# Issuing both halves of the input on ScalarE's DMA queue

**Profiler page.** The page is one execution under the profiler, slowest core; times in us unless marked ns, Lnnn a source line. Parts: engine busy times, 40 slices in busy tenths (PEclk is TensorE's granted clock), DMA queues, the critical chain, the costliest instruction groups (busy, mean ns, idle before and its releaser), DMA issues.

```text
span 626.9 us, 12071 instructions; the slowest of 8 cores (624.5 to 626.9 us)
## 1 busy us (share of the span) xinstructions
PE 613.7 (98%) x4014; PEld 572.8 (91%) x4014; DVE 355.9 (57%) x690; ACT 285.5 (46%) x534; POOL 138.6 (22%) x98
## 2 busy tenths in 40 slices
PE   7999989999999999999999999999999999999996
PEld 7898878888989999999989987789999999999995
DVE  3889755674337499999998885218310133334001
ACT  4754537654346577777657646234211211112111
POOL 4021311110005333333725763203001000000000
PEclk9999989999999999999999999999999999999999
DMA  8982672220636697878968876568758798898821
GB/s 243 334 229 46 152 251 69 67 71 2 185 101 157 201 279 210 238 215 213 285 218 246 221 212 193 177 198 265 236 173 268 217 302 267 259 269 268 263 81 39
DMA packets 37838, 124.15 MB, mean 198 GB/s; under 512 B 7089, under 2 KB 7489, under 8 KB 37762
## 3 DMA queue, kind: packets, MB, share of 16 engines
q1 hardware_dynamic: 37778, 123.38, 65.6%
HBM read 121.96 MB, written 1.40 MB: 197 GB/s over the span
## 4 chain that ended last, share of the span: by engine, by line
PE 88%; DVE 5%; issue 4%; ACT 1%; DMA 1%; DVEq 0%; POOL 0%; SPq 0%; ACTq 0%; POOLq 0%
PE banks L603 19%; PE banks L577 17%; PE banks L649 12%; PE banks L777 10%; PE banks L578 8%; PE banks L951 7%; PE banks L894 2%; PE banks L899 2%; PE banks L725 2%; DVE yy L1322 1%; PE banks L766 1%; DMA x<-xin 1%; PE banks L793 1%; PE banks L805 1%; PE banks L770 1%
## 5 line engine op out<-in xcount | busy, mean ns | idle before, releaser
L578 PE MATMUL banks<-h,wl 128*128 128x210 f32 (+1 forms) x352 | 91.3, 259 | 0.0
L577 PE MATMUL banks<-h,wh 128*128 128x420 f32 (+1 forms) x288 | 90.1, 375 | 0.8 <-DVE gate L1035 0.8
L603 PE MATMUL banks<-hf,raw 128*128 128x146 f32 x608 | 77.1, 287 | 0.0
L603 PEld LDWEIGHTS banks<-hf,raw 128*128 128x128 f32 x608 | 76.3, 189 | 0.0
L578 PEld LDWEIGHTS banks<-h,wl 128*128 128x128 f32 x352 | 67.1, 191 | 0.2 <-issue 0.2
L577 PEld LDWEIGHTS banks<-h,wh 128*128 128x128 f32 x288 | 54.1, 188 | 3.6 <-issue 1.4
L1688 ACT ACTIVATE banks<-apad,vec_s 128x210 f32<-128x210 f32 (+1 forms) x44 | 22.1, 501 | 67.4 <-DVE apad L1041 64.5
L577 PE MATMUL banks<-h,whx 128*128 128x420 f32 x160 | 49.0, 369 | 0.0
L777 PE MATMUL banks<-wfh,xth 128*128 128x512 f32 x112 | 45.5, 407 | 2.1 <-DVE xtl L1102 2.1
L993 DVE TENSOR_TENSOR wl<-raw,wh 128x1024 fp32r<-128x1024 f32 x27 | 41.4, 1548 | 6.7 <-ACT wh L1453 6.7
L603 PE MATMUL banks<-hf,rawx 128*128 128x146 f32 x352 | 45.0, 287 | 0.0
(11 more groups left out here) (259 smaller groups left out, 1351.7 us busy)
## 6 DMA issues: line engine op xcount, KB each, us to landing
raw<-w SPq DMA_DIRECT2D x136, 512.0 KB, 5.0
rawx<-w SPq DMA_DIRECT2D x64, 512.0 KB, 5.2
wfr<-w SPq DMA_DIRECT2D x8, 512.0 KB, 11.6
xt<-xpt SPq DMA_DIRECT2D x7, 512.0 KB, 7.2
xk<-xpk SPq DMA_DIRECT2D x7, 512.0 KB, 5.5
lng_s<-lng SPq DMA_DIRECT2D x2, 512.0 KB
lnb_s<-lnb SPq DMA_DIRECT2D x2, 512.0 KB
x<-xin SPq DMA_DIRECT2D x2, 452.0 KB, 7.4
```

What stands on the lines that cost most here:

```text
L577: pe.matmul(bank[:, 0:2 * T], hi, rhs, start=first, stop=skip, skip_group_check=skip)
L578: return pe.matmul(bank[:, 0:T], lo, rhs[:, 0, :], start=False, stop=last or skip, skip_group_check=skip)
L603: mm = pe.matmul(bank[:, 0:T1], raw_unit(u)[:, k * P:(k + 1) * P], src[:, k, :], start=k == 0, stop=k == KD - 1)
```

**Starting point.**

| what | value |
|---|---|
| median of 3 runs | 628.4 us (628.2 to 648.18) |
| the profiled execution's own time | 628.53 us |
| its span, slowest core | 626.9 us (cores: 624.5 to 626.9) |
| mean granted TensorE clock, cores | 0.997 to 0.999 |
| VectorE / ScalarE / GpSimd busy | 57% / 46% / 22% |
| SyncE's issues of x, each 452 KB | 2, median 7.4 us to landing |
| SyncE's issues of units 0 to 7, each 512 KB | 8, median 11.6 us to landing |
| chain that ended last, by engine | PE 88%, DVE 5%, issue 4%, ACT 1%, DMA 1% |

**Reference program.**

```python
def rms_norm(x, gain):
    y = xf * lax.rsqrt(jnp.mean(xf * xf, axis=-1, keepdims=True) + EPS)
    return y * gain
def ab_mixer(h, ...):
    proj = jnp.einsum('btd,de->bte', h, w_in)
    q, fz, i_in, g, p = proj[..., :o1], proj[..., o1:o2], proj[..., o2:o3], proj[..., o3:o4], proj[..., o4:]
    ...
```

**Modification.** Both halves of x are issued by ScalarE on its own DMA queue, ahead of everything else in its program. The vectors and all weight units stay on SyncE's queue, in the same order.

```diff
@@ block.sync
-                half = KD // 2
                 sy.dma_start(vec[:, :], vec_d).then_inc(vec_loaded, 16)
-                sy.dma_start(x[:, 0:half, :], xin_d[:, 0:half]).then_inc(x_loaded[0], 16)
-                unit(0)
-                unit(1)
-                sy.dma_start(x[:, half:KD, :], xin_d[:, half:KD]).then_inc(x_loaded[1], 16)
-                for u in range(2, 8):
+                for u in range(8):
                     unit(u)
@@ block.scalar
+                half = KD // 2
+                act.dma_start(x[:, 0:half, :], xin_d[:, 0:half]).then_inc(x_loaded[0], 16)
+                act.dma_start(x[:, half:KD, :], xin_d[:, half:KD]).then_inc(x_loaded[1], 16)
                 act.wait_ge(con_set, 4)
                 table(0, ACT.Exp)
                 act.wait_ge(vec_loaded, 16)
```

**Estimate beforehand.** The prediction took the kernel to be bound by TensorE, running without a gap from weight unit 1 on: 628.4 + 1.1 (1.6 more bytes' time less 0.5 earlier start), less some 0.3 slack, gives 629.2 us, range 626.9 to 631.6.

**Outcome.** The kernel needs nearly the same time, 0.28% more.

| | before | after |
|---|---|---|
| median, all runs of the comparison | 629.05 us (8 runs) | 631.14 us (8 runs) |
| profiled execution's own time | 628.53 us | 630.18 us |
| its span, slowest core | 626.9 us | 628.6 us |
| x, issue to landing, median | 7.4 us | 6.8 us |
| units 0 to 7, issue to landing, median | 11.6 us | 12.4 us |

In some executions of either kernel, three of the eight of after among them (646.86 to 700.45 us), the cores of one die run at a lower granted clock and take longer; the medians in the table include them, and all ratios in this document leave them out. The ratio of after to before is 1.0028, with a 95% interval of 1.0016 to 1.0041: the kernel became about 1.8 us slower, and that is outside its noise, though well within 2%.

The account below looks back on a forecast made before the run.

Parts of the forecast that it names:

- Unit 1's transfer ends last: At kernel start: weight unit 1's transfer, not x's first half, sets when TensorE runs without a gap; split products start at 13.24 us.
- for the earlier start: Credit on unit 1's delay at kernel start: half 0 starts perhaps 0.5 us earlier, so 1.6 us more becomes 1.1 us.
- slack: Some 0.3 us between VectorE's low part of unit 1 and TensorE's first split product, deducted from the 1.1 us shift.
- the 0.8 us: Net rise in kernel time: 1.1 us shift less some 0.3 of slack, taking 628.4 to 629.2 us.
- If the queues share evenly: Early DMA transfers: with even sharing, unit 1 is done after 2.04 MB in place of 1.59 MB, about 1.6 us more.
- Half 1 lands about 1 us earlier, but its norm products stand behind unit 1's in program order: x's second half at kernel start: lands about 1 us earlier, but TensorE's program puts its norm products after unit 1's.
- TensorE takes over nearly the whole shift and keeps it: TensorE, busy 98% of the span, carries the 1.1 us delay, less some 0.3 of slack, into the kernel's time.

**Why the prediction was right.**

**The cause.** Before, TensorE's split product with weight unit 1 started as soon as that unit had arrived and had been split, just as the plain product with unit 0, which fills the time until then, ended (both at 12.96 us in the mean). The second half of x, 452 KB, stood behind unit 1 on the one queue. The change let it travel beside and ahead of unit 1, on the same 16 DMA engines. Unit 1's high part then started at 12.11 us in the mean of the cores and not at 10.30, the first split product at 14.75 and not at 12.96, and TensorE, busy 98% of the span, kept most of that: the time rose by the ratio 1.0028 (1.0016 to 1.0041), about 1.8 us. Two runs show that it is the second half's bytes ahead of unit 1, and not the second queue: with the second half put ahead of the weights on the one old queue the ratio was 1.0027, with unit 1's high part at 12.26 us; with only the first half moved to ScalarE's queue it was 0.9991 (0.998 to 1.0001), no difference that can be told from noise, with unit 1's high part at 10.15 us. With only the second half moved the ratio was 1.0027 as well, but there x's first half came late too (first use at 8.57 us), and on five of eight cores the plain product, not unit 1, held the split product back.

**"Unit 1's transfer ends last", and not x's arrival: right.** The first half of x was first used 0.68 us earlier after the change (6.33 for 7.01 us), and it bought nothing: TensorE's first norm product moved by 0.07 us, and the split product waited for unit 1. On cores 1, 2 and 5 x was in use from 5.15 to 5.62 us, but the first norm product started at 7.82 to 7.83, behind the warming products that stand ahead of it in TensorE's program.

**The size of the shift: the direction right, two deductions wrong.** The prediction reckoned 0.45 MB more ahead of unit 1, at 281 GB/s 1.6 us, less 0.5 us "for the earlier start". That credit failed. The first issue of x moved from 1.51 to 1.06 us, but SyncE's queue had issued the vectors at 1.06 us before the change as well, and in neither trace did the DMA engines move anything before 2 us. Where only the first half of x was moved, with the same earlier issue and nothing more ahead of unit 1, unit 1's high part started 0.15 us earlier in the mean, which is little beside the spread of the cores. Without the credit the sum is 1.6 us; measured was 1.81 us. The rate may be the rest: 281 GB/s is the mean of 0 to 40 us, and from 2 to 10 us the engines moved 246 GB/s before and 247 after. At that rate 0.45 MB takes an estimated 1.8 us, though from 10 to 12 us they moved over 300, so this isn't settled.

The further deduction, 0.3 us of "slack" between unit 1's low part and the first product, failed too. It isn't slack but the handover from VectorE to TensorE: it was 0.26 us on core 1 before (12.98 to 13.24) and 0.25 after (14.46 to 14.71). The split product shifted by 1.79 us, all of it. So the 0.8 us that the prediction put on top of before is less than half of the measured 1.8; the measured 631.14 us lies within the range of 626.9 to 631.6, near the upper end, because that range, 4.7 us, is wide against the effect.

**"If the queues share evenly": the bytes came out as reckoned, the share itself isn't shown.** What the sum needs is that all of x is in before unit 1, and it was: the squares of the second half start at 10.86 us in the mean and unit 1's high part at 12.11. With the same bytes in a fixed order on one queue unit 1's high part started at 12.26, so an even share or any other that lets x finish first fits. Nor did the second queue add much bandwidth: the 16 engines moved 293 GB/s between 2 and 24 us before and 298 after (means of eight cores). The Trainium skill, DMA: Bandwidth & Descriptors, section Issuing engines are not separate DMA queues, says that transfers issued by different engines run on the same 16 DMA engines and interleave, and that issuing from several saves the sequencer's time alone; the two rates agree with it. What did change here is who arrives when.

**"Half 1 lands about 1 us earlier, but its norm products stand behind unit 1's in program order": right, and it is the other half of the cause.** The squares of the second half started 1.36 us earlier (10.86 for 12.22 us), and TensorE stood idle while their norm products could have run. With these four products, 1.7 us, moved ahead of the split product, and the transfers left as the change made them, the kernel took 629.03 us, a ratio of 0.9995 (0.9984 to 1.0006).

**"TensorE takes over nearly the whole shift and keeps it": nearly.** The value products at 23 us are 1.92 us late. The mean span of all cores, over the executions that the ratios rest on, is 627.2 us, where that of the kernel before was 626.0 us in the later comparisons, 1.2 us more; the slowest core's span rose by 1.6 us in the mean (629.0 for 627.4). Some of the shift thus seems to be taken up later. Where between 25 us and the end it is taken up was not tried.

**What the prediction didn't name.** On one core of the profiled execution the wait was followed by a lowered granted clock, and the split product with unit 1 took 1.6 us longer. With the wait filled by products whose results aren't used no core had a lowered clock there, and the ratio was still 1.0026 (1.0012 to 1.0039), so it isn't the main cause.

**What to carry to other kernels.**

In these runs a second queue gave an early transfer no bandwidth of its own (293 GB/s with one queue, 298 with two): it took it from the transfer that it now overtook. Before moving a load, list what is first needed in the compute engine's program order, and ask of every byte moved forward what it pushes back; here x was needed in two halves, and only the first belonged ahead of the weights. If a load does arrive earlier, its consumer has to stand earlier in the program too, or the engine waits beside work that is ready.

**What the runs showed of the hardware.**

After the 2.13 us wait the granted clock of core 5 was 0.83 in the stretch of 12 to 16 us and 0.74 in that of 16 to 20 us, so part of each was at the lower of the two levels (1.2 and 2.4 GHz); before the wait TensorE had been busy since 1.7 us. After the 2.06 us wait of core 6 and the 1.97 us wait of core 1 it stayed at 1.00, as on all other cores of that execution. The Trainium skill, TensorE: Matmul & The Clock Gate, Part 1, tells that the lower clock is the state of an idle engine and that activity releases it, which agrees with core 5, back at 1.00 from 20 us; these runs don't show why core 5 alone fell.

Two kernels whose transfers arrive in a like order, one with two queues and one with one queue, had the start of unit 1's high part within 0.2 us of each other (12.11 and 12.26 us) and the same time (ratios 1.0028 and 1.0027).
